# Modulation vectors by column groups and by row sums; output projection, norm and router by token tiles

## The edit

The first two modulation vectors (`scale`) come from eight row blocks of w_ada, 128x2048 in float32 and not split: for each, four matmuls with 32 columns of weights write four column groups of one PSUM bank. The other four vectors are sums on VectorE: for each row block k, `silu(c)` of the partition times the block is added into `sums` (`add_gates`), which starts from the bias laid out by the identity; a matmul with all ones then adds over the partitions and leaves the sum on every partition (`ada`). The biases of `scale` are added to the columns. The input projection's chunks are reordered (`qr` 0 ahead of `ka` 0), and x is loaded and normed ahead of ctx. The output projection goes by token tiles, with the norm behind each tile, and so do the transposes, the logits and the choice of the four experts; the selection matrix of the first expert is built right behind the ranks. The order in which the slots are filled and what frees them are changed to fit. The 24 MB of w_ada are read as before.

```diff
-    out = [("ada", c, 0, c * CW) for c in range(4)]
+    out = []
     def w_in(kind, c):
         return (kind, c, 0, IN_COLS[kind] + c * CW)
-    out += [w_in("qa", 0), w_in("qa", 1), w_in("ka", 0)]
+    out += [w_in("qa", 0), w_in("qa", 1), w_in("qr", 0), w_in("ka", 0)]
     for pair in range(2):
-        out += [w_in("qr", pair), w_in("kr", pair)]
+        out += [w_in("kr", pair)] if pair == 0 else [w_in("qr", pair), w_in("kr", pair)]
         for h in (2 * pair, 2 * pair + 1):
             out += [w_in("vr", h), w_in("gr", h)]
-    def ada(c):
-        return ("ada", c, 0, c * CW)
-    out += [w_in("gate_r", 0), w_in("gate_r", 1), ada(4), w_in("gate_a", 0), ada(5), w_in("gate_a", 1), ada(6)]
+    out += [w_in("gate_r", 0), w_in("gate_r", 1), w_in("gate_a", 0), w_in("gate_a", 1)]
     for col in range(2):
         out += [("ret_o", 2 * col + kh, kh * D, col * CW) for kh in range(2)]
-        out += [ada(7 + 2 * col)] + ([ada(8)] if col == 0 else [])
-    out += [("attn_o", c, 0, c * CW) for c in range(2)] + [ada(11)]
-    out += [("out", c, 0, c * CW) for c in range(2)] + [ada(10)]
+    out += [("attn_o", c, 0, c * CW) for c in range(2)]
+    out += [("out", c, 0, c * CW) for c in range(2)]
     return out
 CHUNKS = chunks()
-NPRE = 2 * len(CHUNKS)
 CHUNK_OF = {c[:2]: n for n, c in enumerate(CHUNKS)}
+def units():
+    out = [("scale", k) for k in range(6)] + [("half", 0)] + [("scale", 6), ("scale", 7)] + [("half", 1)]
+    gates = [(g, k) for g in range(2) for k in range(KB)]
+    behind = {("vr", 2): 2, ("gr", 2): 1, ("vr", 3): 2, ("gr", 3): 1, ("gate_r", 0): 1, ("gate_r", 1): 1,
+              ("gate_a", 0): 1, ("gate_a", 1): 1, ("ret_o", 0): 1, ("ret_o", 1): 1, ("ret_o", 2): 1, ("ret_o", 3): 1,
+              ("attn_o", 0): 1, ("attn_o", 1): 1}
+    for n, c in enumerate(CHUNKS):
+        if n:
+            out += [("half", 2 * n), ("half", 2 * n + 1)]
+        for _ in range(behind.get(c[:2], 0)):
+            out.append(("gates",) + gates.pop(0))
+    assert not gates
+    return out
...
-    plan = [(("ada", 0), "act")] + [(("xT", k), "act" if k % 2 else "dve") for k in range(KB)]
-    plan += [(("ada", c), "act") for c in range(1, 4)] + [(("cols",), "dve")]
+    plan = [(("xT", j), "act" if j % 2 else "dve") for j in range(4)] + [(("scale",), "act"), (("cols",), "dve")]
...
+    for j in range(4):
+        at(slots.index(("qa", 0, 3)), ("cT", j), "act" if j % 2 else "dve")
+    first = slots.index(("kr", 0, 2))
...
-    at(slots.index(("gate_r", 1, 3)), ("ada", 4), "act")
-    at(slots.index(("gate_a", 0, 3)), ("ada", 5), "act")
-    at(slots.index(("gate_a", 1, 3)), ("ada", 6), "act")
+    for j in range(4):
+        at(slots.index(("gate_a", 1, 3)), ("ada", j), "act")
...
-    plan += [(("ret_o", 0, t), "dve") for t in (2, 3)]
-    plan += [(("ada", 7), "act"), (("ada", 8), "act")]
-    plan += [(("ret_o", 1, t), "dve") for t in (2, 3)]
-    plan += [(("b1", 0), "act"), (("ada", 9), "act")]
+    plan += [(("b1", 0), "act")]
+    plan += [(("ret_o", c, t), "dve") for c in range(2) for t in (2, 3)]
     plan += [(("attn_o", c, t), "dve") for c in range(2) for t in (2, 3)]
-    plan += [(("ada", 11), "act")]
     plan += [(("yT", j), "dve") for j in range(4)]
-    plan += [(("bc", j), "act") for j in range(6)]
-    plan += [(("out", c, t), "dve") for c in range(2) for t in (2, 3)]
-    plan += [(("ada", 10), "act")]
-    plan += [(("h2T", j), "act") for j in range(4)]
-    plan += [(("logits",), "dve"), (("bc", 6), "act"), (("bc", 7), "act")]
+    plan += [(("out", 0, 2), "dve"), (("ada", 4), "act"), (("ada", 5), "act"), (("out", 1, 2), "dve")]
+    plan += [(("out", c, 3), "dve") for c in range(2)]
+    plan += [(("ada", j), "act") for j in (6, 7)]
+    for t in range(2):
+        plan += [(("h2T", t, j), "act") for j in range(2)] + [(("logits", t), "dve")]
     plan += [(("rank",), "dve"), (("combT",), "dve")]
...
+        def unit_released(n):
+            unit = UNITS[n]
+            if unit[0] == "scale":
+                return (scale_used, unit[1] + 1) if unit[1] < KB - 1 else (psum_full, TILE_AT[("scale",)] + 1)
+            if unit[0] == "gates":
+                return gates_summed, KB * unit[1] + unit[2] + 1
+            return chunk_released(unit[1] // 2)
...
                 if n >= 8:
-                    sp.wait_ge(*chunk_released(n // 2 - 4))
-                sp.dma_start(raw[n % 8][:], half_source(n)).then_inc(raw_in[n % 8], 16)
+                    sp.wait_ge(*unit_released(n - 8))
+                if unit[0] == "half":
+                    dst, src = raw[n % 8][:], half_source(unit[1])
+                elif unit[0] == "scale":
+                    dst = raw[n % 8][:].rearrange("p a b -> p (a b)")
+                    src = w_ada[0, unit[1] * P:(unit[1] + 1) * P, 0:2 * D]
+                else:
+                    dst = raw[n % 8][:].rearrange("p a b -> p (a b)")
+                    src = w_ada[0, unit[2] * P:(unit[2] + 1) * P, (2 + 2 * unit[1]) * D:(4 + 2 * unit[1]) * D]
+                sp.dma_start(dst, src).then_inc(raw_in[n % 8], 16)
             sp.dma_start(cols_in[:].rearrange("p a k -> p (a k)"), vectors).then_inc(in_cols, 16)
-            load(0)
-            load(1)
+            sp.dma_start(rows[:, 2:4, :], x[0].rearrange("(t p) d -> p t d", p=P)).then_inc(in_rows, 16)
             sp.dma_start(ident[:], consts[:, C_ID:C_ID + P]).then_inc(in_ident, 16)
-            sp.dma_start(rows[:, 2:4, :], x[0].rearrange("(t p) d -> p t d", p=P)).then_inc(in_rows, 16)
-            sp.dma_start(rows[:, 0:2, :], ctx_in[0].rearrange("(t p) d -> p t d", p=P)).then_inc(in_rows, 16)
-            sp.dma_start(sel[:], consts[0:5, C_SEL:C_SEL + 2 + P]).then_inc(in_ident, 16)
-            sp.dma_start(mod1[4:5, :], b_ada[:, 0:2048]).then_inc(in_bada, 16)
-            for n in range(2, 8):
+            sp.dma_start(sel[:], consts[:, C_SEL:C_SEL + 8]).then_inc(in_ident, 16)
+            for n in range(10):
                 load(n)
+            sp.dma_start(rows[:, 0:2, :], ctx_in[0].rearrange("(t p) d -> p t d", p=P)).then_inc(in_context, 16)
...
-                elif s in (6, 7):
-                    full(sp, ("ada", 11))
-                elif s in (16, 17):
-                    full(sp, ("bc", 5))
-                elif s in (0, 1):
-                    full(sp, ("out", 0, 3))
-                elif s in (2, 3, 10, 11, 14):
-                    full(sp, ("out", 1, 3))
-                elif s in (4, 5, 8, 9):
-                    full(sp, ("ada", 10))
+                elif s < 8:
+                    sp.wait_ge(*unit_released(NPRE - 8 + (s - NPRE) % 8))
+                elif s == 16:
+                    sp.wait_ge(y_ready, 4)
+                elif s == 15:
+                    full(sp, ("yT", 3))
+                elif s in (10, 11):
+                    sp.wait_ge(*chunk_released(len(CHUNKS) - 2))
                 else:
-                    sp.wait_ge(h2_ready, 2)
+                    sp.wait_ge(*chunk_released(len(CHUNKS) - 1))
...
+            def add_gates(unit):
+                _, i, k = unit
+                acc = sums[i][:]
+                if k == 0:
+                    if i == 0:
+                        full(dve, ("av", AH - 1))
+                    else:
+                        full(dve, ("oT", RH - 1, 1))
+                    st.link(dve.tensor_tensor(acc.rearrange("p (j n) -> p j n", n=P),
+                                              ident[:].unsqueeze(1).broadcast_to([P, 16, P]),
+                                              bias2[:, 16 * i:16 * i + 16].unsqueeze(2).broadcast_to([P, 16, P]), ALU.mult))
+                else:
+                    dve.wait_ge(gates_summed, KB * i + k)
+                s = unit_landed(dve, unit)
+                dve.scalar_tensor_tensor(acc, raw[s][:].rearrange("p a b -> p (a b)"), silu_c[:, k, 0:1], acc,
+                                         ALU.mult, ALU.add).then_inc(gates_summed, 1)
...
-                    m = bank_of(name)[:, 0:32].rearrange("p (a k s) -> p a k s", a=2, s=2)
-                    st.link(dve.tensor_scalar(scale1[:], m[:, 1], 1.0, None, ALU.add))
-                    st.link(dve.tensor_tensor(scale1[:], scale1[:],
-                                              cols_in[:, 2, :].unsqueeze(2).broadcast_to([P, KB, 2]), ALU.mult))
-                    ins = dve.tensor_copy(shift1[:], m[:, 0])
-                    done(ins)
+                    was_read(dve, ("xT", 2))
+                    was_read(dve, ("xT", 3))
+                    m = bank_of(name)[:, 0:32].rearrange("p (j n s) -> p n j s", n=4, s=2)
+                    def both(i):
+                        return cols_in[:, i, :].rearrange("p (n j) -> p n j", n=2).unsqueeze(3).broadcast_to([P, 2, 4, 2])
+                    sc = scale1[:].rearrange("p (n j) s -> p n j s", n=2)
+                    st.link(dve.tensor_tensor(sc, m[:, 2:4], both(BIAS1 // KB + 1), ALU.add))
+                    st.link(dve.scalar_tensor_tensor(sc, sc, 1.0, both(2), ALU.add, ALU.mult))
```

(176 more changed lines are left out.)

185 lines of the change are left out of this document (98 added, 87 removed).

## The computation

```python
mod = silu(c) @ w_ada + b_ada              # (1024,) @ (1024, 6144); mod_c the same from c_ctx
sh1, sc1, g1, sh2, sc2, g2 = split(mod, 6)
h  = rms_norm(x, norm1) * (1 + sc1) + sh1  # hc from ctx with mod_c
qr, kr, vr, gr, qa, ka, va, gate_r, gate_a = split(h @ w_in)       # context: kr, vr, ka, va
o_r = bidir_retention(...)                 # 4 heads, rotary q and k
o_a = attention(...)                       # 8 heads on 2 key heads, QK norm, rotary
y = sigmoid(gate_r) * ((silu(gr) * rms_norm(o_r)) @ w_ret_o) + sigmoid(gate_a) * (o_a @ w_attn_o)
x = x + g1 * (y @ w_out)
h2 = rms_norm(x, norm2) * (1 + sc2) + sh2
logits = h2 @ w_router + b_router          # top 4 of 32 experts, softmax over the four
for e in range(32):
    a = h2 @ w1[e] + b1[e]; gate, up = a[:, :1024], a[:, 1024:]    # clamped to 7
    moe += comb[:, e] * ((gate * sigmoid(1.702 * gate) * (up + 1)) @ w2[e] + b2[e])
x = x + g2 * moe
```

## The kernel as it stood

| | |
|---|---|
| time, median of 3 (lowest to highest) | 1542.27 us (1539.32 to 1545.02) |
| profiled execution | 1543.92 us, span 1542.1 us |
| busy share of the span: TensorE, VectorE, ScalarE, GpSimd | 96%, 33%, 24%, 4% |
| mean granted clock of TensorE | 0.978 |
| HBM read | 490.07 MB |

### One profiled run, no edit

How to read it: one execution, slowest core, us unless ns; L and a number is a source line. 1 busy time by engine, 2 the same in 40 slices (tenths; PEclk the granted TensorE clock), 3 DMA queues, 4 the chain that set the end, 5 groups by cost and what they waited for, 6 DMA issues and landing times.

```text
span 1542.1 us, 18730 instructions
## 1 busy us (share of the span) xinstructions
PE 1481.2 (96%) x7068; PEld 827.8 (54%) x7068; DVE 514.5 (33%) x1038; ACT 372.2 (24%) x526; POOL 55.3 (4%) x37
## 2 busy tenths in 40 slices
PE   4999999999989999999999999999999999999996
PEld 4777777878777865444434434444444444334332
DVE  5786434513556661121221211211212212211212
ACT  6654455334555441100100100000000000000000
POOL 0101031103000000000000000000000000000000
PEclk9899999999999986999999999999999999999999
DMA  9633113062567576999999999999999999999996
GB/s 345 234 109 109 55 55 109 28 218 68 209 222 273 205 308 261 386 420 422 421 422 422 422 422 422 421 422 422 422 422 422 422 422 422 422 422 422 421 421 284
DMA packets 100655, 491.78 MB, mean 319 GB/s; under 512 B 9272, under 2 KB 9917, under 8 KB 51422
## 3 DMA queue, kind: packets, MB, share of 16 engines
q1 hardware_dynamic: 100608, 491.15, 79.1%
HBM read 490.07 MB, written 1.05 MB: 318 GB/s over the span
## 4 chain that ended last, share of the span: by engine, by line
PE 72%; DMA 11%; SPq 7%; DVE 5%; ACT 3%; issue 2%; DVEq 0%; ACTq 0%
PE bank L1462 21%; PE bank L1473 10%; DMA wx<-in_w_exp_in 9%; SPq L521 7%; PE bank L1239 7%; PE bank L1241 7%; PE bank L1240 7%; PE bank L1452 6%; PE bank L1502 3%; DVE wl L786 2%; PE bank L1256 2%; PE bank L1344 2%; DMA wx<-in_w_exp_out 2%; PE bank L1484 2%; PE bank L1332 1%
## 5 line engine op out<-in xcount | busy, mean ns | idle before, releaser
L1462 PE MATMUL bank<-wx,xg 128*64 128x512 f32 x2048 | 472.8, 601 | 9.6 <-DMA wx<-in_w_exp_in 7.5
L1462 PEld LDWEIGHTS bank<-wx,xg 128*64 128x64 f32 x2048 | 137.8, 137 | 289.8 <-issue 258.5
L1473 PE MATMUL bank<-wx,act_t 128*64 128x512 f32 x1024 | 232.4, 596 | 1.2 <-DMA wx<-in_w_exp_out 1.2
L786 DVE TENSOR_TENSOR wl<-raw,wh 128x2048 fp32r<-128x2048 f32 x78 | 176.7, 2310 | 48.7 <-ACT wh L551 48.7
L1239 PE MATMUL bank<-wh,hH 128*128 128x512 f32 x416 | 172.9, 416 | 6.4 <-DVE wl L786 4.2
L760 ACT ACTIVATE a_sb<-bank 128x512 f32<-128x512 f32 x32 | 19.1, 597 | 642.6 <-PE bank L1462 642.6
L1241 PE MATMUL bank<-wh,hL 128*128 128x512 f32 x416 | 163.7, 393 | 0.0
L1240 PE MATMUL bank<-wl,hH 128*128 128x512 f32 x416 | 163.4, 393 | 0.0
L551 ACT ACTIVATE wh<-raw 128x2048 fp32r<-128x2048 f32 x78 | 144.8, 1904 | 46.2 <-PE bank L1241 41.1
L1473 PEld LDWEIGHTS bank<-wx,act_t 128*64 128x64 f32 x1024 | 70.5, 137 | 133.7 <-issue 125.0
L1166 DVE COPY a_sb<-bank 128x512 f32<-128x512 f32 x32 | 22.1, 691 | 353.6 <-PE bank L1462 353.6
(11 more groups left out here) (216 smaller groups left out, 1188.4 us busy)
## 6 DMA issues: line engine op xcount, KB each, us to landing
wx<-in_w_exp_in SPq DMA_DIRECT2D x256, 1024.0 KB, 25.9
wx<-in_w_exp_out SPq DMA_DIRECT2D x128, 1024.0 KB, 26.2
raw<-in_w_in SPq DMA_DIRECT2D x38, 1024.0 KB, 7.4
raw<-in_w_ada SPq DMA_DIRECT2D x24, 1024.0 KB, 7.9
raw<-in_w_ret_o SPq DMA_DIRECT2D x8, 1024.0 KB, 7.1
raw<-in_w_attn_o SPq DMA_DIRECT2D x4, 1024.0 KB, 7.5
raw<-in_w_out SPq DMA_DIRECT2D x4, 1024.0 KB, 6.3
rows<-in_x SPq DMA_DIRECT2D x1, 1024.0 KB, 9.6
```

Of the source, the lines that this page charges most:

```text
L786: dve.tensor_tensor(wl[n % 8][:], raw[n % 8][:], wh[n % 4][:].bitcast(f32), ALU.subtract) \
L1462: last = pe.matmul(banks[4 + c][half * HALF:(half + 1) * HALF, :], xg[:, k, :], wx[slot_of(m)][:, half * FF + c * CW:half * FF + (c + 1) * ...
L1473: last = pe.matmul(banks[6][half * HALF:(half + 1) * HALF, :], act_t[:, 2 * c + s, :], wx[slot_of(m)][:, s * D + half * CW:s * D + (half + ...
```

## Expected

TensorE was taken to bound the kernel before about 600 us, the experts' weight stream behind that; 14 + 34 + 9 = 57 us off 1542.3 us gave 1485 us, range 1470 to 1501 us.

## Timing with the edit

New time over old: 0.9721, so faster.

The kernel after takes 1500.8 us (median of 4, 1498.4 to 1501.7) against 1543.6 us of the kernel before on the same chip: a ratio of 0.9721, 95% interval 0.9699 to 0.9743. It is faster by 43 us; 57 us was forecast, and the time lies at the upper end of the stated range.

The account below looks back on a forecast made before the run.

Parts of the forecast that it names:

- The middle: Gates to output projection: modulation chunks 4 to 11 leave TensorE's order, 30 us of matmuls and 4 us of waits; 34 us less.
- The strongest way to be slower: Projections: VectorE's sums hold load buffers and starve them of weights, all 36 us exposed, near 1555 us; chance of slower 0.01.
- the start: Input projection: its first tile can begin sooner, after w_ada blocks landing near 33 us and 5 us more; 14 us less.
- the tail: Behind the output projection: without the last chunk's two splits and copy, by tiles, the first gather comes about 9 us sooner.
- the end follows the first expert: Expert part: the kernel's end should follow the time the first expert starts, almost microsecond for microsecond.

## Review

### Why the prediction was right in direction and too high in size

**What held.** The gain is TensorE's own time in the stretch from the gates to the output projection. The modulation's later chunks stood there as 16 matmuls each of 0.23 us, in one order with everything else. Seven of the eight lay in that stretch, which are 112 x 0.23 = 26 us. That stretch shrank from 151.1 us (396.5 to 547.6) to 112.4 us (394.8 to 507.2), by 38.7 us, which is nine tenths of the measured 43 us. That the cause is the matmuls' time, and not the splits of the weights that ScalarE and VectorE no longer make, is shown by putting 28 float32 matmuls of 0.86 us back at those seven places and no splits: the kernel took 1523.2 us instead of 1500.8 us, and 24 us of work cost 22 us. By the Trainium skill, "FP8 and Floating Point Precision", section "TensorE Precision Notes", a true float32 matmul makes four passes; 0.86 us against 0.23 us for a product with rounded parts in this trace agrees.

**The middle came out above its term, and partly by luck.** The forecast was 34 us for eight chunks and their waits. The counted mechanism gave 31 us: 26 us for seven chunks, and TensorE's waits of 7.5 us fell to 2.2 us (3.1 us of them had been for the copy of a modulation row, 4.4 us for low parts of weights). The eighth chunk stood behind the output projection, from 571.4 to 575.0 us, beside the last norm; TensorE then waited 3.5 us for that norm, so by the trace the 3.7 us counted for this chunk bought nothing; no run put it back. The other 7 us were in no term of the sum. Six broadcasts that stood in one block between the attention output and the output projection took 8.4 us; of the all-ones matmuls in their place, four lie in the stretch and took 3.4 us, and two lie in the output projection. The 16 matmuls of the chunk behind the retention output took 5.3 us where 3.7 us were counted, as the granted clock was 0.78 from 504.2 to 512 us. These are 5.0 and 1.6 of the 7.4 us.

**The strongest way to be slower did not come.** It was that VectorE's 16 sums hold the load buffers and starve the projections. The 16 sums took 2.35 us each, 37.5 us where 36 us were estimated. With every sum done twice, 38 us more of VectorE, the kernel took 1503.1 us instead of 1500.8 us. The sums are hidden, and even twice as many nearly are.

**The step that failed most: the start.** Counted were 14 us, because the input projection would start that much sooner. It started 16.0 us sooner (36.6 against 52.6 us; the last block of w_ada landed at 29.8 us, not 33, and what follows it took 6.8 us, not 5), and at the gates 394.8 against 396.5 us, 1.7 us were left. A lead of TensorE at one point was carried to the end as if nothing behind it could be late. In the kernel before, the norm and the transposes of the context's rows lay ahead of the projection, beside the loads. Now they lie behind its first tiles, in the same queues of ScalarE and VectorE as the rotary work and the splits. TensorE's waits in the projection rose from 5.7 to 14.7 us; half of the transposes, 3.7 us, moved behind the start; and the granted clock was 0.79 from 36.6 to 60 us, where it had been 0.92 in the first 27 us of the projection. These are 9.0 and 3.7 of the 14.3 us lost; the remaining 1.6 us would fit the lower clock, which was not tested apart. With the context's norm alone moved earlier, the wait of 5.6 us went, one of 11.4 us came for the next chunk's weights, and the gates began at 395.1 us as before. With that chunk's halves rounded ahead of the context's modulation as well, they began at 391.2 us, while four kernels with the front part unchanged had them at 394.7 to 397.0 us. So the order in those two queues is part of the loss, 3.6 us of it recovered by these two moves; 11.5 us of waits stayed, and where the rest of the lead went is argued from the waits, not shown by a run. By the Trainium skill, "TensorE: Matmul & The Clock Gate", section "Architectural detail: the array is 16× 32×32, not 1× 128×128", ScalarE and VectorE are strict first-in first-out. By that rule a split behind the modulation waits for it, and the traces agree: the wait for that chunk's weights was 11.4 us behind the modulation and 2.8 us with the split ahead of it.

**The second step that failed: the tail.** Counted were 9 us behind the output projection, above all from two splits of 4.5 us and their copy that stood in the chain of waits. From the output projection's start to the first gather the kernel gained 3.0 us. The splits ended at 567.3 us, but the last matmul of the output projection was issued only at 571.2 us, and the norm of the last tile needs that one:

```profile
571.17 0.39 PE L1241 MATMUL bank<-wh,yL 128*128 128x512 f32 x1
```

```profile
567.29 0.61 DVE h L1001
...
572.39 0.70 DVE h L1001
...
578.72 3.45 PE bank L1256 x16
582.17 3.67 PE bank L1414 x32
585.84 3.68 PE bank L1394 x4
589.52 0.57 PE bank L1423 x2
```

These are the kernel before. VectorE (L1001) reads an earlier bank right behind the splits, and the last bank at 572.39 us, 0.8 us behind its last matmul's end, where it is 0.1 us in the kernel after. So the splits held back the end by 0.7 us at most.

What else the tail shows: from the end of the last matmul to the first gather it took 22 us and then 17.5 us, while the output projection itself grew from 23.4 to 25.2 us with two of the all-ones matmuls in it. Of the gain of 4.4 us, 3.5 us lie behind the logits (585.84 to 593.47 us before, 546.07 to 550.14 us after): the last two broadcasts, 3.68 us (L1394), no longer stand between the logits and the ranks, only one token tile's choice of experts is left there, and the first selection matrix is built earlier. How these three divide was not tested. Ahead of that, the logits took more. The 32 records of the logits took 3.67 us at a granted clock of 0.97, and then 3.13 and 3.61 us for 16 each at 0.59 and 0.50; with the context's norm and the next chunk's halves moved earlier, 16 took 1.96 us in a stretch at 0.89. So 3.1 us of the missing 6 us went to the clock. The logits by token tile gained nothing beside the projection, since the transposes of tile 0 stand behind its last matmul in TensorE's order: the trace has them at 534.2 us, behind the last matmul at 532.3 us and two all-ones matmuls. With the output projection put back by column halves alone, the kernel took 1502.5 us, and the difference is about 1 us in the traces.

**The sum.** Forecast were 14 + 34 + 9 = 57 us; the traces have 1.7 + 38.7 + 3.0 = 43.4 us at the first gather, and 42.9 us at the end. The total lies in the stated range because the middle gave 4.7 us more than its term, while start and tail gave 12.3 and 6.0 us less. That the end follows the first expert held within half a microsecond: behind the first expert matmul both kernels take 934.5 to 934.9 us.

### What to carry to other kernels

Where one engine runs a fixed order almost without gaps, its own time in that order is what work costs, and moving work to an engine with slack pays nearly in full; fillers put back at the same places show it in one run. That holds for the stretch between gates and output projection here; behind the last matmul of the output projection TensorE waited, and by the trace the chunk taken away there bought nothing. A lead won at the start is worth only what the feeding engines can keep: ask what used to be done in the time that is saved, and where in their queues it now stands. A piece of a chain of waits is a saving only if nothing that the next step also needs ends later; compare it with the last matmul's time before counting it.

### What the runs showed of the hardware

Float32 matmuls with 128x32 weights and 512 columns, four to the four column groups of one bank, ran back to back from 16 us on at full clock. Twenty of them took 4.71 us:

```profile
16.01 4.71 PE L1360 MATMUL bank<-raw,silu_c 128*32 128x512 f32 x40
```

That is 0.94 us for four, where one with 128 columns of weights took 0.86 us (1.72 us for two). By the Trainium skill, "TensorEngine Tiling (Array Packing)", section "When to Use Tiling", 32 columns of weights allow four column tiles; the trace agrees, with four for little more than the price of one. The last four took 1.98 us, behind waits for the loads and in a window, 20 to 40 us, whose granted clock was 0.66:

```profile
20.00:40.00 20.00, 10.97 (x49) 5.12 (x42) 6.26 (x14) 6.18 (x8) 0.00 (x0) 0.66 0.97 371
```

The stretch between the output projection and the first gather has short work with gaps, and its length follows the clock: 14.9 us at a mean granted clock of 0.89, 16.7 us at 0.72 and 17.7 us at 0.66, for the same instructions in three kernels; two more have 18.0 us at 0.65 and 18.1 us at 0.64. The last tile's logits (16 records) took 1.96 us in the first and 3.61 us in the third. That is up to 3 us between kernels that no edit made, and it has to be taken off before a difference of that size is given to one.
